# Decode-state readout of a retention layer: the product with the query moved from TensorE to ScalarE and VectorE, TensorE left with a sum over partitions

## What was changed

A new event "dot" stands where "step" stood, right behind the next step's "prep". In it ScalarE multiplies the first half of the state by the query, one scalar for each partition, into a new tile `rq` (two buffers), and VectorE adds the second half times its query to that. TensorE's "step" moves one event of work further on and sums the 128 partitions of `rq` with four matmuls in place of eight; their weights are a slice of a tile that is zero but for one column of ones. The state's buffer counts as read when VectorE has finished "dot". The constants of the list change from 6.5 to 6.2 and from 1.0 to 0.6.

```diff
@@ -170,7 +170,7 @@
 PROJ_BANKS = 3
 RS_BANK, TURN_BANK, SUM_BANK = 3, 4, 5
 DEFERRED = (2, 3)
-STEP_EVERY = 6.5
+STEP_EVERY = 6.2
 VALUES_TO_STEP = 18.0
 
 
@@ -204,7 +204,7 @@
             main += [(("taps", g), 0.0), (("ct", g), 0.5)]
     proj(("ga", 0))
     proj(("cb", 1))
-    order, ends = [], []
+    order, due, ends = [], [], []
     now, last, n = 0.0, 0.0, 0
     values_at = {}
     for event, work in main:
@@ -216,21 +216,25 @@
             continue
         if ends:
             order.append(ends.pop(0))
+        if due:
+            order.append(("step", due[0]))
+            if due[0] % NS == NS - 1:
+                ends += [(what, due[0] // NS) for what in ("rsT", "sqr", "ss")]
+            due.pop()
         if n < H * NS and n // NS in values_at and now - values_at[n // NS] > VALUES_TO_STEP \
                 and now - last >= STEP_EVERY:
             order.append(("prep", n))
             if n:
-                order.append(("step", n - 1))
+                order.append(("dot", n - 1))
+                due.append(n - 1)
             n += 1
             last = now
-            now += 1.0
-            if n % NS == 1 and n > 1:
-                ends += [(what, n // NS - 1) for what in ("rsT", "sqr", "ss")]
+            now += 0.6
         elif n == H * NS and now - last >= STEP_EVERY:
-            order.append(("step", n - 1))
-            ends += [(what, H - 1) for what in ("rsT", "sqr", "ss")]
+            order.append(("dot", n - 1))
+            due.append(n - 1)
             n += 1
-    assert n > H * NS and not ends
+    assert n > H * NS and not due and not ends
     order += [("proj", ("ga", 1), j) for j in range(4)]
     for name in ("wa", "gb", "wb"):
         for g in range(2):
@@ -344,7 +348,9 @@
         st = view(14000, 2, DV)
         sq = view(15100, NV, T)
         rinv = view(16160, T)
-        qsm = view(16424, 2, 2, NS * 32)
+        rq = view(16424, 2, DV)
+        one_col = view(21576, 63)
+        qv = view(21640, 2, 2 * NS)
         ks = view(17448, 2, 2 * NS)
         S = [view(17480 + 1024 * n, 2, DV) for n in range(3)]
         vb = [view(20552 + 512 * n, DV) for n in range(2)]
@@ -434,6 +440,7 @@
         S_out = [sem(f"S_out{n}") for n in range(3)]
         vb_in = [sem(f"vb_in{n}") for n in range(2)]
         S_scaled, S_new, S_read = sem("S_scaled"), sem("S_new"), sem("S_read")
+        rq_half, rq_ready, rq_used = sem("rq_half"), sem("rq_ready"), sem("rq_used")
         sq_ready, sq_half, sq_sum = sem("sq_ready"), sem("sq_half"), sem("sq_sum")
         rT_ready, ctok_out, merged_ready = sem("rT_ready"), sem("ctok_out"), sem("merged_ready")
         saved, kept_in, kept_read = sem("saved"), sem("kept_in"), sem("kept_read")
@@ -575,7 +582,9 @@
             pool.memset(stat[:, :], 1.0).then_inc(const_set, 1)
             pool.memset(ones[:, :], 1.0).then_inc(const_set, 1)
             pool.memset(rg[:, :, :, :], 0.0).then_inc(const_set, 1)
-            pool.memset(qsm[:, :, :, :], 0.0).then_inc(const_set, 1)
+            pool.memset(one_col[:, :], 0.0).then_inc(const_set, 1)
+            pool.wait_ge(const_set, 4)
+            pool.memset(one_col[:, 31:32], 1.0).then_inc(const_set, 1)
             pool.memset(xsT[:, :, :], 0.0).then_inc(const_set, 1)
             pool.memset(ones_b[:, :], 1.0).then_inc(const_set, 1)
             pool.memset(hs[:, :], 0.0).then_inc(hs_zero, 1)
@@ -587,11 +596,7 @@
                 h, b = divmod(n, NS)
                 if n >= 3:
                     pool.wait_ge(S_out[n % 3], 16 * (n // 3))
-                    was_h, was_b = divmod(n - 3, NS)
-                    if was_b == NS - 1:
-                        was_filled(pool, ("rs", was_h))
-                    else:
-                        pool.wait_ge(S_read, (NS - 1) * was_h + was_b + 1)
+                    pool.wait_ge(S_read, n - 2)
                 pool.dma_start(S[n % 3], src[b, h].rearrange("(k p) v -> p k v", p=128)).then_inc(S_in[n % 3], 16)
 
             def load_v(n):
@@ -712,6 +717,19 @@
                     n = which[0]
                     ac.wait_ge(S_in[n % 3], 16 * (n // 3 + 1))
                     ac.activation(S[n % 3], S[n % 3], ACT.Copy, scale=gamma(n // NS)).then_inc(S_scaled, 1)
+                    continue
+                if what == "dot":
+
+                    n = which[0]
+                    h, b = divmod(n, NS)
+                    ac.wait_ge(S_new, n + 1)
+                    if n >= 2:
+                        was_h, was_b = divmod(n - 2, NS)
+                        if was_b == NS - 1:
+                            was_filled(ac, ("rs", was_h))
+                        else:
+                            ac.wait_ge(rq_used, (NS - 1) * was_h + was_b + 1)
+                    ac.activation(rq[:, n % 2, :], S[n % 3][:, 0, :], ACT.Copy, scale=qv[:, h % 2, b:b + 1]).then_inc(rq_half, 1)
                     continue
                 h = which[0]
                 if what == "v":
@@ -973,7 +991,7 @@
                 v.tensor_scalar(dst, src, 1.0 / D, EPS, ALU.mult, ALU.add).then_inc(out_sem, 1)
 
 
-            v.wait_ge(const_set, 6)
+            v.wait_ge(const_set, 7)
             own(v.memset(stat[:, 15:16], EPS))
             for t in TILE_ORDER:
                 n = ROWS[t]
@@ -1030,6 +1048,15 @@
                                                S[n % 3][:, 0, :], ALU.mult, ALU.add))
                     v.scalar_tensor_tensor(S[n % 3][:, 1, :], vb[n % 2], ks[:, h % 2, NS + b:NS + b + 1],
                                            S[n % 3][:, 1, :], ALU.mult, ALU.add).then_inc(S_new, 1)
+                elif what == "dot":
+
+                    n = which[0]
+                    h, b = divmod(n, NS)
+                    v.wait_ge(rq_half, n + 1)
+                    v.scalar_tensor_tensor(rq[:, n % 2, :], S[n % 3][:, 1, :], qv[:, h % 2, NS + b:NS + b + 1],
+                                           rq[:, n % 2, :], ALU.mult, ALU.add).then_inc(rq_ready, 1)
+                    v.wait_ge(rq_ready, n + 1)
+                    v.sem_inc(S_read, 1)
                 elif what == "step" and which[0] % NS == NS - 1:
 
                     h = which[0] // NS
@@ -1064,7 +1091,7 @@
                     if h >= 2:
                         was_filled(v, ("rs", h - 2))
                     for half in range(2):
-                        own(v.tensor_copy(qsm[:, h % 2, half, 0:33 * (NS - 1) + 1:33], qT[:, 2 * (h % 2) + half, LP:T]))
+                        own(v.tensor_copy(qv[:, h % 2, NS * half:NS * (half + 1)], qT[:, 2 * (h % 2) + half, LP:T]))
                         v.tensor_copy(ks[:, h % 2, NS * half:NS * (half + 1)], kT[:, 2 * (h % 2) + half, LP:T])\
                             .then_inc(qs_ready, 1)
                     v.wait_ge(qs_ready, 2 * (h + 1))
@@ -1454,14 +1481,13 @@
                     h, b = divmod(n, NS)
                     use = ("rs", h)
                     bank = fill(pe, use) if b == 0 else psum[RS_BANK]
-                    pe.wait_ge(S_new, n + 1)
-                    for half in range(2):
-                        for j in range(NV):
-                            ins = pe.matmul(bank[32 * j:32 * (j + 1), 0:128], qsm[:, h % 2, half, 32 * b:32 * (b + 1)],
-                                            S[n % 3][:, half, 128 * j:128 * (j + 1)],
-                                            start=b == 0 and half == 0, stop=b == NS - 1 and half == 1)
+                    pe.wait_ge(const_set, 7)
+                    pe.wait_ge(rq_ready, n + 1)
+                    for j in range(NV):
+                        ins = pe.matmul(bank[32 * j:32 * (j + 1), 0:128], one_col[:, 31 - b:63 - b],
+                                        rq[:, n % 2, 128 * j:128 * (j + 1)], start=b == 0, stop=b == NS - 1)
                     if b < NS - 1:
-                        ins.then_inc(S_read, 1)
+                        ins.then_inc(rq_used, 1)
                     else:
                         fills(ins, use)
                 elif what == "rsT":
```

## The program it belongs to

```python
S_new = chunk_decay * S + jnp.einsum('bhkd,bhkv->bhdv', kb * k_decay, vb)   # returned: ret_sample
...
scores = jnp.einsum('bhqd,bhkd->bhqk', qb, kb) * decay_mask
intra = jnp.einsum('bhqk,bhkv->bhqv', scores, vb)
cross = jnp.einsum('bhqd,bhdv->bhqv', qb * q_decay, S)
```

## Where the time went without the edit

| | |
|---|---|
| time, median of 3 runs (range) | 1470.33 us (1469.5 to 1471.92) |
| the profiled execution: its time, its span | 1471.44 us, 1469.6 us |
| granted TensorE clock, mean of the span | 0.996 |
| busy: PE, PEld, DVE, ACT, POOL | 93%, 48%, 24%, 16%, 7% |
| chain that ended last, by engine | DMA 54%, PE 42%, DVE 1%, ACT 1% |
| its largest parts by line | DMA ring<-in_w_pairs 48%, PE L1358 19%, PE L1644 11%, DMA out_ret_sample<-arena 4% |
| stretch 60 to 200 us | PE busy 140.00 of 140.00 us; DMA share 0.80, 278 GB/s |
| stretch 235 to 320 us | PE busy 83.02 of 85.00 us; DMA share 0.76, 280 GB/s |
| stretch 615 to 1470 us | PE busy 767.55 of 855.00 us; DMA share 0.99, 420 GB/s |

### Profiler output for the unedited kernel

How to read it: one execution, slowest core, us unless ns; L and a number is a source line. 1 busy time by engine, 2 the same in 40 slices (tenths; PEclk the granted TensorE clock), 3 DMA queues, 4 the chain that set the end, 5 groups by cost and what they waited for, 6 DMA issues and landing times.

```text
span 1469.6 us, 18209 instructions
## 1 busy us (share of the span) xinstructions
PE 1364.5 (93%) x7487; PEld 704.1 (48%) x7487; DVE 358.4 (24%) x666; ACT 233.2 (16%) x355; POOL 98.1 (7%) x166
## 2 busy tenths in 40 slices
PE   7999999999999989999989889889898898898987
PEld 6667658778888544423333233233232332332323
DVE  3224332532321231221212212212122122121222
ACT  1122222211000431111001111110011111100112
POOL 1022212210000210000000000000000000000000
PEclk9999999999999999999999999999999999999999
DMA  9788867774442459999999999999999999999995
GB/s 372 293 291 280 287 213 283 295 278 183 158 157 115 172 226 427 427 429 429 428 429 429 429 429 429 429 429 428 429 429 429 428 429 428 428 429 429 429 428 233
DMA packets 52323, 518.73 MB, mean 353 GB/s; under 512 B 6223, under 2 KB 6527, under 8 KB 19998
## 3 DMA queue, kind: packets, MB, share of 16 engines
q1 hardware_dynamic: 37418, 468.56, 76.2%
q0 software_dynamic: 12784, 45.34, 9.2%
q10 hardware_dynamic: 2084, 4.30, 0.8%
HBM read 496.55 MB, written 21.67 MB: 353 GB/s over the span
## 4 chain that ended last, share of the span: by engine, by line
DMA 54%; PE 42%; DVE 1%; issue 1%; ACT 1%; POOL 0%; SPq 0%; POOLq 0%; DVEq 0%; ACTq 0%
DMA ring<-in_w_pairs 48%; PE bank L1358 19%; PE bank L1644 11%; DMA out_ret_sample<-arena 4%; PE bank L1401 3%; PE bank L1495 2%; PE bank L1685 1%; DMA k_kept<-arena 1%; PE bank L1460 1%; DMA arena<-v_decode 1%; PE bank L1597 1%; PE bank L1611 1%; PE bank L1449 0%; PE bank L1438 0%; POOL arena L595 0%
## 5 line engine op out<-in xcount | busy, mean ns | idle before, releaser
L1644 PE MATMUL bank<-ring,arena 128*64 128x512 f32 x2048 | 461.2, 596 | 66.2 <-DMA ring<-in_w_pairs 64.7
L1358 PE MATMUL bank<-arena,ring 128*128 128x264 f32 x1536 | 350.1, 388 | 0.0
L1644 PEld LDWEIGHTS bank<-ring,arena 128*64 128x64 f32 x2048 | 141.3, 137 | 368.5 <-issue 273.7
L1358 PEld LDWEIGHTS bank<-arena,ring 128*128 128x128 f32 x1536 | 290.0, 190 | 53.4 <-issue 5.0
L1685 PE MATMUL bank<-ring,arena 128*64 128x512 f32 x1024 | 229.3, 595 | 11.6 <-DMA ring<-in_w_pairs 11.5
L1685 PEld LDWEIGHTS bank<-ring,arena 128*64 128x64 f32 x1024 | 70.8, 137 | 153.7 <-issue 124.3
L1283 DVE TENSOR_SCALAR arena<-bank 128x512 f32<-128x512 f32 x32 | 22.1, 691 | 242.6 <-PE bank L1644 242.6
L1302 DVE COPY arena<-bank 64x512 f32<-64x512 f32 x32 | 21.9, 683 | 237.9 <-PE bank L1685 237.9
L668 POOL CAST arena<-cst 128x128 bf16 x17 | 5.0, 294 | 907.9 <-PE bank L1674 907.9
L1273 DVE TENSOR_TENSOR hs<-hs,bank 128x256 f32<-128x256 f32 x16 | 6.7, 421 | 216.9 <-PE bank L1607 216.9
L1597 PEld LDWEIGHTS bank<-arena 128*128 128x128 bf16 x816 | 52.0, 100 | 15.9 <-issue 15.9
(11 more groups left out here) (214 smaller groups left out, 843.2 us busy)
## 6 DMA issues: line engine op xcount, KB each, us to landing
ring<-in_w_pairs SPq DMA_DIRECT2D x192, 2048.0 KB, 24.6
ring<-in_w_mixer SPq DMA_DIRECT2D x60, 1024.0 KB, 9.3
arena<-in_state_ret POOLq DMA_DIRECT2D x32, 512.0 KB, 6.8
out_ret_sample<-arena POOLq DMA_DIRECT2D x32, 512.0 KB, 6.2
arena<-v_decode POOLq DMA_DIRECT2D x32, 256.0 KB, 7.7
out_ret_prompt<-arena ACTq DMA_DIRECT2D x4, 512.0 KB, 4.8
hx<-in_x_prompt SPq DMA_DIRECT2D x2, 512.0 KB, 4.2
v_kept<-arena ACTq DMA_DIRECT2D x2, 512.0 KB, 9.2
```

Of the source, the lines that this page charges most:

```text
L1358: ins = pe.matmul(bank[:, 0:T], weight(n + k // 4, k % 4)[:, 128 * j:128 * (j + 1)], rhs[:, k, :], start=k == 0, stop=k == KD * groups - 1)
L1644: ins = pe.matmul(out, xgT[:, k, 64 * e:64 * (e + 1)], held(n, 2 * D * (k % W1_KS) + c), start=False, stop=k == KD - 1)
```

## On the chip

The kernel now needs 1.5% more time.

| | before | after |
|---|---|---|
| time, median | 1469.91 us | 1493.51 us |
| ratio, 95% interval | | 1.0153 [1.0135, 1.017] |
| span of the profiled execution | 1469.6 us | 1491.1 us |

A forecast was written before the change was run, and what follows sets the result against it. It took TensorE in the mixer as the bound, with a chain of state stores and loads almost level. New waits and later loads +5 us, less 3 us kept of 9, made +2 us: 1472 us, between 1463 and 1482.

The forecast's parts named there:

- two costs of 5 us together: At TensorE's steps and the state buffers' loads: new waits for the sum plus loads waiting longer for their reader, estimated +5 us.
- 3 us of shorter steps: TensorE's 32 steps in the mixer: 0.57 to 0.29 us each gives back 9 us, of which some 3 us is kept.
- the size of the waits: TensorE before its step: it stands wherever the sum comes late; priced within 5 us, together with the longer load wait.
- the sum ready 3.6 us behind the slot: VectorE's addition ends 2.9 us behind the step's start; with the dot's 0.75 us, the sum is ready just when TensorE asks.
- the rotations and the taps: VectorE work that may stand ahead of the state's additions and dot, making TensorE wait; priced within the 5 us.
- the late release: State buffers: a buffer's load waits 3 us longer for its reader; priced within the 5 us, together with TensorE's waits.
- the second chain: State store, its landing, next load into its buffer: almost level with TensorE, not shortened, so only some 3 of 9 us kept.
- the mixer's end passes on whole: Later stretches, fed by the weights' DMA, start when the mixer ends, so a microsecond gained or lost there reaches the end.

## Review

### Why the prediction had the direction and missed the size

The prediction was 1472 us, between 1463 and 1482, slower the likeliest: two costs of 5 us together against 3 us of shorter steps. It was 1493.5 us.

**The main cause.** The change put VectorE's product with the query into the next slot, behind the next state's additions, and let TensorE ask for its sum one projection later. Before, TensorE's step rested on a state finished a slot earlier. In the changed kernel TensorE stood 27.7 us before its steps. With TensorE reading a product one slot old (a kernel that leaves out the right place of each sequence's sum), these waits fell to 0.5 us and the time from 1493.5 to 1478.7 us; with the right sums and TensorE's step a whole slot later, but for one head's end, they fell to 10.2 us and the time to 1480.3 us. With the product made in the same slot as the state, which removes this wait and the second cause below, the kernel took 1467.0 us, a ratio of 0.9979 [0.9956, 1.0003] to the kernel before, with the product's work on ScalarE and VectorE all in it. So the loss lay in where the product stood, not in what it cost.

**The step that failed: the size of the waits.** The prediction counted VectorE's additions and the product and found the sum ready 3.6 us behind the slot, just when TensorE asks for it, and named the rotations and the taps as what might stand ahead. It priced that, and the late release, at 5 us; the waits at the step alone were 27.7 us. Six of the fourteen are 1.15 to 1.33 us long, where it had about none; in three of these TensorE's work between slot and step was not a projection of 3.7 us but score products of 2.8 us. It left out the end of a head, a reciprocal of 1.80 us and eight products of some 3 us on VectorE, which the order of work puts into the same slots just ahead of the additions: three waits of 5.44, 4.50 and 5.18 us, 15.1 of the 27.7. A run with that one event moved behind the product took 1480.6 us.

**A cost it didn't see: the clock.** Behind the three long waits the granted clock was 0.81 to 0.84 over the next 9 to 10 us, that is, a part of each stretch at the lower of its two levels (1.2 and 2.4 GHz); before, the comparable stretch from 236 to 245 us had 1.00. The projections took 355.0 us instead of 350.1, and 349.7 us in the run with the end of a head behind the product. The Trainium skill, "TensorE: Matmul & The Clock Gate", section "What's actually happening", says that the gate has a half-rate and a full-rate state only, and that an idle array falls to half rate; the trace agrees as far as it goes: behind the pause of 4.50 us the clock was 0.57 from 236 to 240 us and 1.00 from 240 to 245.

**The late release, named but too small.** The prediction said that a buffer's load would wait 3 us longer for its reader. The loads' waits for their reader rose from 12.3 to 108.7 us, and since GpSimd issues load and store in order, a load that waits for the product holds up the next state's store too. Most of the 108.7 us went with TensorE's stalls: with the product one slot old and the release as changed they were 35.3 us. A kernel without any such product, with TensorE's old step and so the release moved one event later, and the ends of the heads with it, took 1473.9 us, a ratio of 1.004 [1.0014, 1.0067]. And from the run with the product one slot old (ratio 1.0055) to that with the product made in its own slot (0.9979), which releases the buffer a slot sooner, it is 0.76%, some 11 us. That second figure rests on two sets of runs, and a part of it may lie in VectorE's order. So the runs put the release's share at some 6 to 11 us, without having singled it out; the first figure alone may be 2 to 10. The Trainium skill, "Perfetto Trace Analysis", section "Optimization Strategy", says that a gap which repeats on the engine that should be saturated can mean too little room for the next tile, by the number of buffers for one. This case bears that out only in part: 14 loads did wait for one of three buffers, but with the same three, and the product in its own slot, TensorE's waits at the step were gone and one load's wait of 4.5 us was left.

**Right in part: the second chain.** That a chain of stores runs level with TensorE was borne out: in the run with the product in its own slot the last chain still runs from store to load to store, from 228 to 296 us. The prediction kept 3 of 9 us of shorter steps because of it. The steps did get shorter, 0.57 to 0.36 us in the chain, at most 6.7 us over 32 steps and not the 9 us that half of the matmuls suggested. That the chain keeps most of this from the end isn't shown: the time of that run is 3 to 5 us under the kernel before, at the edge of what can be told apart, while in its profiled execution, the fastest of its ten, the first long wait for expert weights began 7.4 us earlier (607.63 against 615.07 us). Right, too, that the mixer's end passes on whole: the first long wait for expert weights moved from 615.07 to 636.55 us, the spans from 1469.6 to 1491.1.

**What stays open.** What the product's own work costs is known only as part of that net 3 to 5 us. The shares of the two causes in the changed kernel aren't additive to the microsecond: one stall holds TensorE and GpSimd at the same time, and the clock follows the stalls.

### What to carry to other kernels

When work moves from the busiest engine to one with room, look not at the room but at how old the operand is when the busy engine asks for it: list all that stands ahead of the new producer in its own engine's order, in every slot, the rare long events first. Put the new producer right behind what it reads, and the consumer a whole slot behind that. Then look at who else waits for the last reader of a buffer: an engine that issues its transfers in order passes one late release on to the transfers behind it.

### What the runs showed of the hardware that was not expected

In the changed kernel a wait of 1.2 us of TensorE left the granted clock at 1.00 (253 to 260 us), while behind waits of 2.91 us (171 to 180 us) and of 4.50 to 5.44 us it was 0.81 to 0.84 over the next 9 to 10 us: the price of those pauses is more than their length. The length doesn't decide alone: in the run with the end of a head behind the product, a wait of 2.84 us was followed by 0.81 (166 to 175 us) and one of 2.90 us by 1.00 (287 to 297 us). Half as many records made a step 0.36 us instead of 0.57, not 0.29. ScalarE's product over 128x512 values from SBUF took 0.711 us on average, against 0.599 us for a copy of as many values from a PSUM bank in the kernel before; the two also differ in the scale, so the source isn't shown to be the reason.
